# Squares of a norm kept in the wide buffer and summed on VectorE, first products in groups of three outputs

## The chip, the cores and the metric

The kernel runs on one core of a Trainium2 chip. The metric is the device time of one execution in microseconds (us); the figure quoted is the median of three runs. The core has five engines that run their own instruction streams and wait for one another by semaphores: TensorE (PE) multiplies matrices into eight PSUM banks, VectorE (DVE) and ScalarE (ACT) do elementwise work, GpSimd (POOL) does a little of it too, and SyncE (SP) issues transfers. The profile shows the clock that TensorE was granted, as a share of its full 2.4 GHz; its other level is 1.2 GHz, 0.5 in the profile.

## The reference

The program is two transformer blocks of two layers each, 512 tokens of 1024 features in float32. Layers of the first block mix (three attentions side by side), attend to a memory and end in a gated feed-forward; each of the three parts has a norm ahead of it and one behind it. Layer 0 of the second block mixes by a dilated attention and a linear recurrence, layer 1 by window means ("pool mixer"); both then attend to a memory with a norm per head and end in a squared-ReLU feed-forward.

```python
def rmsnorm(x, g):
    xf = x.astype(jnp.float32)
    y = xf * lax.rsqrt(jnp.mean(xf * xf, axis=-1, keepdims=True) + EPS)
    return (y * g.astype(jnp.float32)).astype(x.dtype)

for l in range(DEPTH):                                  # first block
    h = rmsnorm(x, g_mix_pre[l]);  ... three attentions ...
    x = x + rmsnorm(mix, g_mix_post[l])
    xo = cross_attention(rmsnorm(x, g_x_pre[l]), rmsnorm(mem, g_x_mem[l]), w_xq[l], w_xkv[l], w_xo[l])
    x = x + rmsnorm(xo, g_x_post[l])
    gate, up = jnp.split(rmsnorm(x, g_ffn_pre[l]) @ w_ffn_in[l], 2, axis=-1)
    x = x + rmsnorm((jax.nn.silu(gate) * up) @ w_ffn_out[l], g_ffn_post[l])
for l in range(DEPTH):                                  # second block
    h = rms_norm(x, mix_norm_g[l])
    x = x + (mixer_attn_rglru(h, ...) if l % 2 == 0 else pool_mixer(h, ...))
    x = x + memory_xattn(rms_norm(x, xattn_norm_g[l]), mem_n, ...)
    x = x + sq_relu_mlp(rms_norm(x, mlp_norm_g[l]), mlp_w1[l], mlp_w2[l])
```

## The kernel before

x stands in SBUF with features on the partitions: `xT[:, c, :]` is chunk c of 8, 128 features by 512 tokens. A product walks **tiles** of weights. A tile is loaded by SP into `stage`, ACT rounds it to `w_hi` (L1191), DVE takes the rest as `w_lo` (L1505), and PE multiplies each 128x128 block three times, hi by hi, hi by lo and lo by hi (L1033, L1034, L1036), 512 tokens wide. The input has the same two halves: `in_hi` by ACT (L1224), `in_lo` by DVE (L1533). A tile holds up to 1024 columns of weights: in a group of four outputs it is two chunks of features by four outputs, 24 matmuls. Splitting runs three tiles ahead (`AHEAD`): while PE does tile i, ACT and DVE split tile i+3.

A **norm ahead of a product** is not applied to the input. The product begins on the unscaled x, and its banks are scaled by the factor of each token (`rstd`) when they leave PSUM. The factor comes from eight squared chunks: ACT squares chunk c (L1210), the first into `sq_sum`, the others into one of two `squares` slots; chunks 1 to 5 are added to `sq_sum` by POOL (L2113) and chunks 6 and 7 by DVE (L1516). Then come the **roots**: PE sums over the features with a vector of ones (L1057, 8 small matmuls), ACT takes the root (L1314), DVE the reciprocal (L1561) and four diagonal matrices (L1551); then the **rows**: PE spreads the diagonals over the partitions (L1071) and ACT copies that to `rstd` (L1323). `run_product` asks for the roots after tile 2 of the first product and for the rows after the first output of tile 3, so the other outputs of tile 3 follow the rows.

Behind a part of the first block stands a **post-norm** whose factor scales `wide` (the part's output, held in SBUF): for each chunk DVE multiplies `wide` by it (`apply`, L1541) and adds it to x (L1544), and ACT and DVE make `in_hi`, the square and `in_lo` of the next pre-norm (`chunk`). In the second block DVE adds straight to x (L1664 or L1667).

The steps are one list, written out in program order by `Schedule`; each engine does its part of every step in that order and waits by semaphores. So where a step stands in the list sets what an engine's queue holds ahead of it. In the pool mixer (`pool_mixer`) a job on the memory (`mem_job`: squares, eight parts `mem_lo` at L1805, tiles of the key product) is advanced step by step between the window sums (`pool_h` L2058, `pool_sum` L2066, `pool_out` L2075, `pool_lo` L2086). In the query product of the memory attention `with_head_norms` starts a norm over each pair of heads when its last bank has left (squares by ACT, sums L1571, roots L1582, diagonals, scalings L1592). In `attention_and_lru` the first four outputs of the product `rg` carry a convolution on DVE as they leave (L1598, L1768, three of L1772).

The order on an engine comes from these lines:

```python
            if norm and n == 2:
                self.roots(norm)
            if norm and n == 3 and part[0] == 0:
                continue
```

Of the kernel before, what the change touches and what calls it, by code (L numbers as in the profile page):

```python
# [45 lines left out]
AHEAD = SPLITS - 1  # L46

# [12 lines left out]
SWA_FEATURES = [((C_SQ + 64 * j, 64), (C_SQ + 64 * (j + 4), 64)) for j in range(4)] + chunk_columns(C_SK, 1)  # L60
MIX_VALUES = ((C_AV, 256), (C_SV, 128))
# [12 lines left out]
class Product:  # L74
# [3 lines left out]
    def __init__(self, key, weights, layer, k, outs, src, data, leave, width=S, k0=0, src0=0, group=4, blocks=0, per=2,  # L78
# [12 lines left out]
        else:  # L91
            self.n_out = len(outs)
            for gi, (m0, g) in enumerate(pieces(len(outs), group)):
# [41 lines left out]
class Schedule:  # L135
# [35 lines left out]
    def product(self, p, banks=None, cut=None, norm=None):  # L171


        for n, tile in enumerate(p.tiles):
# [4 lines left out]
            if cut and n in cut:  # L179
                parts = [range(outs[a], outs[a] + m) for a, m in cut[n]]  # L180
            for part in parts:
                for m in part if tile["c"] == 0 else ():
                    self.held[self.take(("out", p.key, m), p.bank_freed(m), banks)] = True
                self.step("product", tile, part)
                if tile["last"]:
                    if norm and part[0] == 0:
                        self.rows(norm)
                    self.step("leave", tile, part)
                for m in part if tile["last"] else ():
                    self.held[self.bank[("out", p.key, m)]] = False  # L190
                yield n, part

    def run_product(self, p, norm=None, beside=None, banks=None, cut=None, after=None):

        n = 0
        if norm:
            first = p.tiles[3]
            cut = {3: [(0, 1), (1, first["g"] - 1)]}
        for n, part in self.product(p, banks, cut, norm):
            if norm and n == 2:  # L200
                self.roots(norm)
            if norm and n == 3 and part[0] == 0:
                continue
            if after:
                after(n, part)
            if beside:
                next(beside, None)
# [3 lines left out]
    def run(self, r, chunks, width, tok, rows, adders, gain=None, x=None):  # L211
        self.runs[r] = dict(width=width, tok=tok, rows=rows, gain=gain, x=x, chunks=chunks, previous=self.last_run,
                            adders=adders)
        self.last_run = r
        for c in range(1, chunks):
# [8 lines left out]
    def pre_norm(self, r, gain, x):  # L224
        self.run(r, KD, S, "rstd_tok", "rstd", ["pool"] * 6 + ["dve"] * 2, gain, x)
# [18 lines left out]
    def post_norm(self, r, n, gain, x, x_new, after):  # L244
# [6 lines left out]
        for c in range(KD + 1):  # L251
# [4 lines left out]
            if c == 2:  # L256
                self.fill_all()

# [106 lines left out]
    def with_head_norms(self, p, norm, norms):  # L365
# [3 lines left out]
        def after(n, part):  # L369
# [4 lines left out]
            if part[-1] in norms and p.tiles[n]["last"]:  # L374
                f = self.head_norm(norms[part[-1]])
                next(f)
                followers.append(f)
# [21 lines left out]
def latents(s, l):  # L399
# [15 lines left out]
    for n, part in s.product(q, (6, 7), cut):  # L415
        heads(part[0] - 1)
        yield
    kv = Product(("kv_up", l), "mla_w_kv_up", l, 1, ((0, 512),), ("lat", l), "in", "kv_up", src0=2, blocks=TB, per=1)
    for n, part in s.product(kv, (6, 7), cut):
        heads(TB + part[0] - 1)  # L420
# [22 lines left out]
def mix(s, l, norm, x):  # L443
    s.phase()
    beside = position_tables(s) if l == 0 else iter(())
    diff = Product(("diff", l), "w_in", l, KD, DIFF_FEATURES, norm, "in", "mix_qk", norm=norm)
# [8 lines left out]
    swa = Product(("swa", l), "w_in", l, KD, SWA_FEATURES, norm, "in", "mix_qk", group=2, norm=norm, half=len(DIFF_FEATURES))  # L455
# [3 lines left out]
    s.attend(Attend(("diff_a", l), "diff", units, 2, ("left_v", (vals.key, TB - 1)), l), 5)  # L459
# [8 lines left out]
    s.attend(Attend(("swa_a", l), "swa", units, 2, ("left_v", (swa.key, len(SWA_FEATURES) - 1)), l), 14)  # L468
# [28 lines left out]
def add_to_x(s, p, n):  # L497

    for tile, part in s.product(p, cut={7: [(m, 1) for m in range(4)]}):
# [3 lines left out]
        if tile == 7:  # L503
            for c in {4: (4,), 5: (5,), 7: (6, 7)}.get(part[0], ()):
                s.step("chunk", n, c, i - 1 if c < 6 else i)


def cross(s, which, l, norm, x, next_gain, post_gain=None):
    w_q, w_o = (("w_xq", "w_xo"), ("xa_w_q_2", "xa_w_o_2"))[which]
    s.phase()  # L510
    q = Product(("xq", which, l), w_q, l, KD, chunk_columns(0, KD), norm, "in", "xq", norm=norm, made=which)
# [30 lines left out]
def ffn(s, l, norm, x, next_n, next_gain):  # L542
    s.phase()
    post = ("post", 1, l, "ffn")
    for half, (a0, n) in enumerate(FF_HALVES):
        made = ("h", 1, l, half)
        p = Product(("ffn_in", l, half), "w_ffn_in", l, KD, ffn_columns(a0, n), norm, "in", "gate_up", norm=norm, made=made,
                    after=s.last_tile() if half else None)
# [1787 lines left out]
```

## Time and profile before

| | |
|---|---|
| runs | 3255.20, 3266.82, 3274.15 us, median 3266.82 us |
| profiled execution | 3254.77 us, span 3253.5 us |
| mean granted clock of TensorE | 0.947 of full speed |
| busy | PE 3058.5 us (94%), DVE 1646.1 (51%), ACT 1254.6 (39%), POOL 128.4 (4%) |
| chain that ended last | PE 81%, DVE 11%, ACT 4%, issue 2% |

A view of the trace by time lists instructions of one engine with their start, their duration and, in brackets, the idle time ahead of them with what ended it. A matmul of 512 columns is listed with its whole latency; the pace is the distance of two starts. The view of waits sums the idle time of an engine by what ended it. The table by stretches gives busy times and the granted clock of a span of time.

### The profile page before, as it was taken

What the parts mean: (1) busy time and instruction counts of PE and PEld (TensorE: products, weight loads), DVE (VectorE), ACT (ScalarE), POOL (GpSimd) and SP (SyncE); (2) the same over time, 40 slices, a digit from 0 to 9 for tenths busy, and PEclk for the clock granted to TensorE, in tenths of its full rate; (3) what the DMA queues carried; (4) which work ended last, traced back from release to release, by engine and by line L of the source; (5) the groups of instructions that cost most, each with busy time, mean ns of one, the idle gap of its engine ahead of it and who ended that gap; (6) DMA issues with size and microseconds to landing.
All of it is one profiled execution on the core that took longest, in us unless ns stands there. A gap on an engine that the chain in (4) does not pass through costs nothing.

```text
span 3253.5 us, 35390 instructions
## 1 busy us (share of the span) xinstructions
PE 3058.5 (94%) x14000; PEld 2470.9 (76%) x14000; DVE 1646.1 (51%) x2781; ACT 1254.6 (39%) x2072; POOL 128.4 (4%) x116
## 2 busy tenths in 40 slices
PE   7998999999989999899999898999999987999999
PEld 6766877788867778777888676777888875788887
DVE  6653465533456454646334577554534457554342
ACT  4555434322244454343222454433423333343141
POOL 1001000000010000000000100000000002000000
PEclk8988999999988799999999898999999987999999
DMA  3102321223221113212332132321233232123222
GB/s 123 33 26 77 115 68 52 91 97 97 91 71 46 36 46 110 84 52 78 97 97 97 58 104 72 108 87 39 91 103 94 94 105 85 39 78 104 97 92 84
DMA packets 78357, 261.99 MB, mean 81 GB/s; under 512 B 8944, under 2 KB 15472, under 8 KB 77552
## 3 DMA queue, kind: packets, MB, share of 16 engines
q1 hardware_dynamic: 77472, 258.25, 24.8%
q8 instruction: 111, 1.82, 0.2%
q10 hardware_dynamic: 720, 1.48, 0.1%
q14 instruction: 54, 0.44, 0.0%
HBM read 257.59 MB, written 2.10 MB: 80 GB/s over the span
## 4 chain that ended last, share of the span: by engine, by line
PE 81%; DVE 11%; ACT 4%; issue 2%; DMA 1%; POOL 0%; DVEq 0%; ACTq 0%; SPq 0%; POOLq 0%
PE bank L1033 21%; PE bank L1036 20%; PE bank L1034 20%; PE bank L1148 5%; PE bank L1164 4%; PE bank L1155 2%; DVE xT L1544 2%; PE bank L1028 2%; DVE w_lo L1505 2%; PE bank L1030 2%; PE bank L1029 2%; PE bank L1071 1%; PE bank L1057 1%; DVE in_lo L1533 1%; DVE wide L1541 1%
## 5 line engine op out<-in xcount | busy, mean ns | idle before, releaser
L1505 DVE TENSOR_TENSOR w_lo<-stage,w_hi 128x1024 fp32r<-128x1024 f32 (+3 forms) x480 | 579.2, 1214 | 977.9 <-ACT w_hi L1191 976.0
L1033 PE MATMUL bank<-in_hi,w_hi 128*128 128x512 f32 (+1 forms) x2400 | 942.6, 393 | 27.6 <-DVE w_lo L1505 11.0
L1036 PE MATMUL bank<-in_lo,w_hi 128*128 128x512 f32 (+1 forms) x2400 | 930.7, 388 | 20.7 <-DVE in_lo L1533 13.8
L1034 PE MATMUL bank<-in_hi,w_lo 128*128 128x512 f32 (+1 forms) x2400 | 927.6, 386 | 0.0
L1191 ACT ACTIVATE w_hi<-stage 128x1024 fp32r<-128x1024 f32 (+3 forms) x480 | 492.7, 1035 | 1007.7 <-PE bank L1036 938.7
L1033 PEld LDWEIGHTS bank<-in_hi,w_hi 128*128 128x128 f32 x2400 | 462.0, 193 | 126.0 <-issue 20.9
L1036 PEld LDWEIGHTS bank<-in_lo,w_hi 128*128 128x128 f32 x2400 | 459.5, 191 | 119.7 <-DVE in_lo L1533 22.9
L1034 PEld LDWEIGHTS bank<-in_hi,w_lo 128*128 128x128 f32 x2400 | 461.3, 192 | 91.9 <-issue 4.2
L1033 PE MATMUL bank<-h_hi,w_hi 128*128 128x512 f32 x864 | 340.8, 394 | 0.0
L1036 PE MATMUL bank<-h_lo,w_hi 128*128 128x512 f32 x864 | 339.8, 393 | 0.0
L1034 PE MATMUL bank<-h_hi,w_lo 128*128 128x512 f32 x864 | 337.7, 391 | 0.0
L2113 POOL TENSOR_TENSOR sq_sum<-sq_sum,squares 128x512 f32<-128x512 f32 (+1 forms) x82 | 105.5, 1286 | 2686.7 <-ACT squares L1210 2683.2
L1036 PEld LDWEIGHTS bank<-h_lo,w_hi 128*128 128x128 f32 x864 | 162.2, 188 | 38.5
L1034 PEld LDWEIGHTS bank<-h_hi,w_lo 128*128 128x128 f32 x864 | 162.2, 188 | 37.6
L1033 PEld LDWEIGHTS bank<-h_hi,w_hi 128*128 128x128 f32 x864 | 162.3, 188 | 35.2
L1407 ACT ACTIVATE turned<-bank 128x256 f32<-128x256 f32 (+2 forms) x208 | 97.1, 467 | 224.3 <-PE bank L1155 224.0
L1155 PEld LDWEIGHTS bank<-ident,exps 128*128 128x128 f32 x584 | 74.3, 152 | 118.7 <-issue 65.8
L1155 PE MATMUL bank<-ident,exps 128*128 128x128 f32 x584 | 114.6, 306 | 27.4 <-ACT turned L1407 11.0
L1148 PE MATMUL bank<-qk 32*128 32x512 f32 (+6 forms) x288 | 118.7, 629 | 10.3 <-DVE stats L1856 5.2
L1224 ACT ACTIVATE in_hi<-xT,gains 128x512 fp32r<-128x512 f32 x88 | 63.3, 720 | 132.7 <-DVE xT L1544 91.0
L1426 ACT ACTIVATE exps<-exps,stats 128x512 f32<-128x512 f32 (+3 forms) x144 | 90.2, 627 | 39.5 <-DVE stats L1872 19.9
L1028 PE MATMUL bank<-w_hi,in_hi 128*128 128x512 f32 (+2 forms) x248 | 94.9, 383 | 2.7 <-DVE qk L1616 1.8
(261 smaller groups left out, 3141.6 us busy)
## 6 DMA issues: line engine op xcount, KB each, us to landing
stage<-weights_dram SPq DMA_DIRECT2D x446, 512.0 KB, 3.5
mem_stage<-memT_dram SPq DMA_DIRECT2D x48, 128.0 KB, 2.5
stage<-weights_dram SPq DMA_DIRECT2D x16, 256.0 KB, 2.5
stage<-weights_dram SPq DMA_DIRECT2D x10, 384.0 KB, 3.0
stage<-weights_dram SPq DMA_DIRECT2D x8, 416.0 KB, 3.1
xT<-xT_dram SPq DMA_DIRECT2D x4, 512.0 KB, 7.6
v_mem<-memT_dram SPq DMA_DIRECT2D x2, 1024.0 KB, 4.8
outT_dram<-xT SPq DMA_DIRECT2D x2, 1024.0 KB, 5.3
```

What stands on the lines that cost most here:

```text
L1028: pe.engine.matmul(out, src_hi[:, p.src0 + c, rows], hi[:, j, :], start=first, stop=False)
L1033: pe.engine.matmul(out, hi[:, j, cols], src_hi[:, p.src0 + c, 0:p.width], start=first, stop=False)
L1034: pe.engine.matmul(out, lo[:, j, cols], src_hi[:, p.src0 + c, 0:p.width], start=False, stop=False)
L1036: mm = pe.engine.matmul(out, hi[:, j, cols], src_lo[:, p.src0 + c, 0:p.width], start=False, stop=last)
L1148: mm = pe.engine.matmul(bank[:, 0:u["width"]], q, keys, start=o == 0, stop=o == len(operands) - 1)
L1155: mm = pe.engine.transpose(bank[:, b * P:(b + 1) * P], exps[:, slot, b * P:(b + 1) * P], t.ident[:, :])
L1164: mm = pe.engine.matmul(bank[:, at:at + v.shape[-1]], turned[:, k % 2, b * P:(b + 1) * P], v, start=b == 0, stop=b == len(values) - 1)
L1191: act.engine.activation(t.w_hi[:, i % SPLITS, 0:n], t.stage[:, s, 0:n], ACT.Copy).then_inc(act.up(sig.w_hi, i), 1)
L1407: act.engine.activation(turned[:, j % 2, 0:w], t.bank[schedule.bank[("turned", a.key, j)]][:, 0:w], ACT.Copy).then_inc(act.up(sig.turn_cop ...
L1426: act.engine.activation(e, e, ACT.Exp, bias=stats[:, neg, c + m:c + m + 1], scale=1.0, accum_out=stats[:, den, c + m:c + m + 1]).then_inc( ...
L1505: dve.engine.tensor_tensor(t.w_lo[:, r, 0:n], t.stage[:, s, 0:n], t.w_hi[:, r, 0:n].bitcast(F32), ALU.subtract).then_inc(dve.up(sig.w_lo, ...
L2113: pool.engine.tensor_tensor(total, total, t.squares[:, schedule.square_slot[(r, c)][0], 0:run["width"]], ALU.add).then_inc(pool.up(sig.add ...
```

## The change

- The squares of a pre-norm's chunks 1 to 7 go to `t.wide[:, c, :]`, whose chunk has just been read, in place of the two `squares` slots. POOL adds none of them; DVE adds all seven in one new step `adds` that stands behind the last `chunk` step and ahead of the product. Post-norms keep slots and POOL.
- The first product behind a norm begins with two groups of three outputs (`group=(3, 3, ...)`), a tile of 768 columns and 18 matmuls. Roots are asked before its tile 6, the third of the second group; rows behind tile 6. The banks of the first group leave only then (`waiting`).
- In `mix` six outputs (the four of the difference attention and two of the sliding one) are made by the first product, three in the background of the attention in place of five; 48 matmuls a layer move. The background is filled four times there, not five.
- In the pool mixer the memory job is advanced eight steps ahead of the roots and one between roots and rows; before it was none and two.

```diff
+NORM_TILE = 6
+FIRST_FEATURES, OTHER_FEATURES = (DIFF_FEATURES + SWA_FEATURES)[0:6], (DIFF_FEATURES + SWA_FEATURES)[6:9]
...
+            if norm and n == NORM_TILE:
+                self.roots(norm)
             for part in parts:
...
                 self.step("product", tile, part)
+                if norm and n == NORM_TILE:
+                    self.rows(norm)
                 if tile["last"]:
-                    if norm and part[0] == 0:
-                        self.rows(norm)
-                    self.step("leave", tile, part)
...
+                    waiting.append((tile, part))
+                left = []
+                while waiting and not (norm and n < NORM_TILE):
+                    from_tile, outs = waiting.pop(0)
+                    self.step("leave", from_tile, outs)
...
     def pre_norm(self, r, gain, x):
-        self.run(r, KD, S, "rstd_tok", "rstd", ["pool"] * 6 + ["dve"] * 2, gain, x)
+        self.run(r, KD, S, "rstd_tok", "rstd", ["dve"] * KD, gain, x, in_wide=True)
...
             if c == 2:
                 self.fill_all()
+        self.step("adds", n)
...
-    diff = Product(("diff", l), "w_in", l, KD, DIFF_FEATURES, norm, "in", "mix_qk", norm=norm)
+    diff = Product(("diff", l), "w_in", l, KD, FIRST_FEATURES, norm, "in", "mix_qk", norm=norm, group=(3, 3))
...
+    for _ in range(8):
+        next(memory, None)
     s.roots(norm)
-    next(memory, None)
     next(memory, None)
     s.rows(norm)
...
+    def adds(r):
+        for c in range(1, KD):
+            add_squares(r, c)
...
-        add_squares(n, c - 1)
...
-    def chunk(n, c, after):
-        add_squares(n, c)
```

How the order of the instructions moves is shown at three places. The names in it are those of the buffers above; the lines of the changed kernel stand some 14 to 17 lower.

First, DVE at the norm ahead of the first feed-forward, from the last `in_lo` on. Before:

```order
L1533 SCALAR_TENSOR_TENSOR in_lo<-xT,gains,in_hi 128x512 x2
L1516 TENSOR_TENSOR sq_sum<-sq_sum,squares 128x512
L1505 TENSOR_TENSOR w_lo<-stage,w_hi 128x1024 x3
L1516 TENSOR_TENSOR sq_sum<-sq_sum,squares 128x512
L1561 RECIPROCAL rstd_tok<-root_tok 128x4
L1551 TENSOR_SCALAR diagonal<-ident,rstd_tok 128x128 x4
```

The change:

```order
L1550 SCALAR_TENSOR_TENSOR in_lo<-xT,gains,in_hi 128x512 x2
L1530 TENSOR_TENSOR sq_sum<-sq_sum,wide 128x512 x7
L1518 TENSOR_TENSOR w_lo<-stage,w_hi 128x768 x5
L1518 TENSOR_TENSOR w_lo<-stage,w_hi 128x1024
L1578 RECIPROCAL rstd_tok<-root_tok 128x4
L1567 TENSOR_SCALAR diagonal<-ident,rstd_tok 128x128 x4
```

The adds stand in one block ahead of the first w_lo, which belongs to tile 3, and the reciprocal behind six splits in place of three.

Second, DVE at the start of the pool mixer, from the adds to the first window sum. Before:

```order
L1516 TENSOR_TENSOR sq_sum<-sq_sum,squares 128x512 x2
L1561 RECIPROCAL rstd_tok<-root_tok 128x4
L1551 TENSOR_SCALAR diagonal<-ident,rstd_tok 128x128 x4
L1805 SCALAR_TENSOR_TENSOR mem_lo<-mem_stage,gains,mem_hi 128x256 x2
L2058 SCALAR_TENSOR_TENSOR h_82<-xT,gains,rstd 128x512
```

The change:

```order
L1530 TENSOR_TENSOR sq_sum<-sq_sum,wide 128x512 x7
L1822 SCALAR_TENSOR_TENSOR mem_lo<-mem_stage,gains,mem_hi 128x256 x8
L1518 TENSOR_TENSOR w_lo<-stage,w_hi 128x1024 x2
L1657 TENSOR_TENSOR kT<-bank,mem_rstd_21 128x256 x2
L1518 TENSOR_TENSOR w_lo<-stage,w_hi 128x1024
L1578 RECIPROCAL rstd_tok<-root_tok 128x4
L1567 TENSOR_SCALAR diagonal<-ident,rstd_tok 128x128 x4
L1518 TENSOR_TENSOR w_lo<-stage,w_hi 128x1024
L1657 TENSOR_TENSOR kT<-bank,mem_rstd_21 128x256 x2
L2075 SCALAR_TENSOR_TENSOR h_82<-xT,gains,rstd 128x512
```

All eight parts of the memory and four tiles of its keys stand ahead of the first window sum now, where two parts stood.

Third, DVE at the end of the query product of the memory attention. Before:

```order
L1551 TENSOR_SCALAR diagonal<-ident,head_roots 128x128 x4
L1592 SCALAR_TENSOR_TENSOR qT<-qT,gains,bank 128x512 x4
L1505 TENSOR_TENSOR w_lo<-stage,w_hi 128x1024 x2
L1598 TENSOR_TENSOR qT<-bank,rstd 128x512 x4
L1571 TENSOR_TENSOR head_sq<-head_sq 128x512 x2
L1582 RECIPROCAL head_roots<-root_tok 128x8
```

The change:

```order
L1518 TENSOR_TENSOR w_lo<-stage,w_hi 128x1024
L1615 TENSOR_TENSOR qT<-bank,rstd 128x512 x2
L1567 TENSOR_SCALAR diagonal<-ident,head_roots 128x128 x4
L1609 SCALAR_TENSOR_TENSOR qT<-qT,gains,bank 128x512 x4
L1588 TENSOR_TENSOR head_sq<-head_sq 128x512 x2
L1599 RECIPROCAL head_roots<-root_tok 128x8
```

The diagonals and scalings of the first pairs of heads now stand between the last outputs' leaving and the sums of the last heads' squares.

## Rows read from the trace of the kernel before

**Rows 1.** The page: busy time, share of the span and instructions of engines.

```profile
PE 3058.5 (94%) x14000; PEld 2470.9 (76%) x14000; DVE 1646.1 (51%) x2781; ACT 1254.6 (39%) x2072; POOL 128.4 (4%) x116
```

**Rows 2.** Waits of PE: line, what it waited for, us in total, times, longest.

```profile
PE bank L1057 <- DVE sq_sum L1516: 35.5, 14, 6.0
```

**Rows 3.** By time, PE at five pre-norms: start, us, instruction, idle before.

```profile
436.69 1.84 PE L1057 MATMUL bank<-ones,sq_sum 128*128 128x1 f32 x8 [3.09 <-DVE sq_sum L1516]
...
582.88 1.83 PE L1057 MATMUL bank<-ones,sq_sum 128*128 128x1 f32 x8 [3.24 <-DVE sq_sum L1516]
...
968.50 1.02 PE L1057 MATMUL bank<-ones,sq_sum 128*128 128x1 f32 x8 [1.58 <-DVE sq_sum L1516]
...
1343.02 1.05 PE L1057 MATMUL bank<-ones,sq_sum 128*128 128x1 f32 x8 [2.54 <-DVE sq_sum L1516]
...
1487.99 1.02 PE L1057 MATMUL bank<-ones,sq_sum 128*128 128x1 f32 x8 [2.22 <-DVE sq_sum L1516]
...
1874.87 1.84 PE L1057 MATMUL bank<-ones,sq_sum 128*128 128x1 f32 x8 [5.96 <-DVE sq_sum L1516]
```

**Rows 4.** By time, the pace of PE ahead of the wait at 582.88.

```profile
576.51 0.39 PE L1036 MATMUL bank<-in_lo,w_hi 128*128 128x512 f32 x1
576.74 0.40 PE L1033 MATMUL bank<-in_hi,w_hi 128*128 128x512 f32 x1
```

**Rows 5.** By time, DVE from the post-norm's chunks to the roots there.

```profile
572.48 1.80 DVE L1544 TENSOR_TENSOR xT<-xT,wide 128x512 f32<-128x512 f32 x1
...
575.67 0.69 DVE L1544 TENSOR_TENSOR xT<-xT,wide 128x512 f32<-128x512 f32 x1
576.28 1.63 DVE L1533 SCALAR_TENSOR_TENSOR in_lo<-xT,gains,in_hi 128x512 fp32r<-128x512 f32 x2
...
578.63 3.50 DVE L1505 TENSOR_TENSOR w_lo<-stage,w_hi 128x1024 fp32r<-128x1024 f32 x3
582.05 0.68 DVE L1516 TENSOR_TENSOR sq_sum<-sq_sum,squares 128x512 f32<-128x512 f32 x1
```

**Rows 6.** Groups by line and shape: instructions, busy us, mean ns, idle before.

```profile
L2113 POOL TENSOR_TENSOR sq_sum<-sq_sum,squares 128x512 f32<-128x512 f32 x68 | 95.3, 1401 | 2470.5 <-ACT squares L1210 2468.3
...
L1544 DVE TENSOR_TENSOR xT<-xT,wide 128x512 f32<-128x512 f32 x48 | 60.3, 1257 | 5.2
...
L1505 DVE TENSOR_TENSOR w_lo<-stage,w_hi 128x768 fp32r<-128x768 f32 x10 | 9.4, 952 | 5.4 <-ACT w_hi L1191 5.4
```

**Rows 7.** Table by stretches: length, busy of each engine, PEclk, DMA share, GB/s.

```profile
582.70:589.60 6.90, 6.72 (x18) 5.04 (x19) 2.22 (x7) 1.59 (x3) 0.00 (x0) 0.51 0.60 202
610.00:936.00 326.00, 324.33 (x1416) 265.35 (x1414) 131.54 (x152) 100.23 (x124) 5.18 (x4) 1.00 0.29 95
```

**Rows 8.** By time, DVE in the first product of all, behind its roots.

```profile
46.43 0.95 DVE L1505 TENSOR_TENSOR w_lo<-stage,w_hi 128x768 fp32r<-128x768 f32 x1
```

**Rows 9.** By time, the product with a convolution: DVE, then PE behind it.

```profile
1881.29 0.69 DVE L1598 TENSOR_TENSOR rg<-bank,rstd 128x512 f32<-128x512 f32 x1 [2.02 <-ACT rstd L1323]
...
1884.84 0.69 DVE L1598 TENSOR_TENSOR rg<-bank,rstd 128x512 f32<-128x512 f32 x1
...
1907.89 0.47 PE L1048 MATMUL bank<-xc_hi,w_hi 128*128 128x512 f32 x1 [1.47 <-DVE xc_lo L1789]
```

**Rows 10.** By time, first memory attention: PE's roots of the norm and of the heads.

```profile
2158.76 0.95 PE L1057 MATMUL bank<-ones,sq_sum 128*128 128x1 f32 x8
...
2194.01 3.55 PE L1057 MATMUL bank<-ones,head_sq 128*128 128x1 f32 x16 [2.22 <-DVE head_sq L1571]
```

**Rows 11.** By time, DVE there: the scaling of two pairs of chunks of the heads.

```profile
2180.05 2.72 DVE L1592 SCALAR_TENSOR_TENSOR qT<-qT,gains,bank 128x512 f32<-128x512 f32 x4 [3.08 <-PE bank L1071]
```

**Rows 12.** By time, DVE in the pool mixer.

```profile
2640.48 1.48 DVE L1516 TENSOR_TENSOR sq_sum<-sq_sum,squares 128x512 f32<-128x512 f32 x2
...
2648.22 0.75 DVE L2058 SCALAR_TENSOR_TENSOR h<-xT,gains,rstd 128x512 f32<-128x512 f32 x1 [2.07 <-ACT rstd L1323]
...
2656.57 0.97 DVE L1805 SCALAR_TENSOR_TENSOR mem_lo<-mem_stage,gains,mem_hi 128x256 fp32r<-128x256 f32 x2 [1.46 <-ACT mem_hi L1355]
```

More of the change, by code:

```diff
@@ L184, in product, with run @@
                 self.step("product", tile, part)
+                if norm and n == NORM_TILE:
+                    self.rows(norm)
                 if tile["last"]:
[L186 to L203 removed]
+                    waiting.append((tile, part))
[3 more added lines that the diff above has]
+                    self.step("leave", from_tile, outs)
+                    left += outs
+                    for m in outs:
+                        self.held[self.bank[("out", p.key, m)]] = False
+                yield n, left
+    def run_product(self, p, norm=None, beside=None, banks=None, cut=None, after=None):
+        for n, left in self.product(p, banks, cut, norm):
             if after:
[L205 removed]
+                after(left)
             if beside:
                 next(beside, None)
[L211 removed]
+    def run(self, r, chunks, width, tok, rows, adders, gain=None, x=None, in_wide=False):
         self.runs[r] = dict(width=width, tok=tok, rows=rows, gain=gain, x=x, chunks=chunks, previous=self.last_run,
[L213 removed]
+                            adders=adders, in_wide=in_wide)
         self.last_run = r
[L215 removed]
+        for c in range(1, chunks) if not in_wide else ():
             b = self.square_turn % 2
@@ L367, in with_head_norms, with after @@
         followers, due = [], []
-        def after(n, part):
+        def after(left):
             nonlocal due
@@ L373, in after @@
                     followers.remove(f)
[L374 to L377, printed above, removed]
+            for m in left:
+                if m in norms:
+                    f = self.head_norm(norms[m])
+                    next(f)
+                    followers.append(f)
             due = list(followers)
@@ L497, in add_to_x @@
 def add_to_x(s, p, n):
-    for tile, part in s.product(p, cut={7: [(m, 1) for m in range(4)]}):
+    for tile, left in s.product(p, cut={7: [(m, 1) for m in range(4)]}):
         i = s.last_tile()
@@ L503, in add_to_x @@
         if tile == 7:
-            for c in {4: (4,), 5: (5,), 7: (6, 7)}.get(part[0], ()):
+            for c in {4: (4,), 5: (5,), 7: (6, 7)}.get(left[0], ()):
                 s.step("chunk", n, c, i - 1 if c < 6 else i)
+    s.step("adds", n)
 def cross(s, which, l, norm, x, next_gain, post_gain=None):
@@ L576, in relu_mlp @@
             last = {t: [(m, 1) for m in range(4)] for t, tile in enumerate(p.tiles) if tile["last"]}
-            for tile, part in s.product(p, cut=last):
-                if p.tiles[tile]["last"]:
-                    s.step("chunk", next_n, part[0], after)
+            for tile, left in s.product(p, cut=last):
+                for m in left:
+                    s.step("chunk", next_n, m, after)
+            s.step("adds", next_n)
         else:
@@ L599, in window @@
                     gain=("od_scale_2", 2 * g), x_old=x, x_new=new, half=2 * g)
-        for tile, part in s.product(p, cut={0: [(0, 1), (1, 1)]}):
-            if part[0]:
+        for tile, left in s.product(p, cut={0: [(0, 1), (1, 1)]}):
+            if left[0]:
                 for c in (2 * g, 2 * g + 1):
@@ L707, in build @@
         s.step("chunk", n, c, None)
+    s.step("adds", n)
     for l in range(DEPTH):
@@ L1204, in square @@
             out = t.sq_sum[:, 0:run["width"]]
+        elif run["in_wide"]:
+            out = t.wide[:, c, :]
         else:
@@ L1556, in roots @@
         blocks = run["width"] // P
-        add_squares(r, run["chunks"] - 1)
+        if not run["in_wide"]:
+            add_squares(r, run["chunks"] - 1)
         tok = t.factors(run)[0]
```

36 lines of the change are left out of this document (20 added, 16 removed).

## The prediction

> **What bounds the kernel now.** I read the busy times first, then the waits of PE, then the stretches around single norms by time. PE is busy 94% of the span, DVE 51%, POOL 4% [rows 1], so the end is set by PE, and a change counts where PE stands still or runs at the lower clock. Among PE's waits the largest group is for `sq_sum` at the roots: 35.5 us in 14 waits [rows 2]. Six of them, from the pre-norms behind post-norms, are shown: 3.09, 3.24, 1.58, 2.54, 2.22 and 5.96, together 18.6 us [rows 3]. The clock adds to that: behind the wait at 582.88 it is 0.51 for 6.9 us, the level of 1.2 GHz, while the long stretch of products from 610 to 936 has 1.00 [rows 7]. Half of 6.9, about 3.4 us, is lost so. The roots at 436.69, 582.88 and 1874.87 took 1.83 to 1.84 us, at the lower level; those behind the shorter waits at 968.50, 1343.02 and 1487.99 took 1.02 to 1.05, at full clock [rows 3].
>
> Why PE waits is seen on DVE. In the post-norm's chunks one operation in each of five chunks takes 1.80 us in place of 0.69 [rows 5]; each stands beside an add of POOL. Over all 48 operations of L1544 the mean is 1.257 us [rows 6]: an excess of 48 x 0.57 = 27 us, some 4.5 us a post-norm. Behind the last `in_lo` DVE then has an add, three splits of 3.50 us together and the last add, and PE's roots start 0.15 us after that [rows 3, 5].
>
> **The change, part by part.**
>
> *Norms behind post-norms, six.* Worked at 582.88. The last `in_lo` ends at 577.91, the roots start 4.97 us later [rows 3, 5]. POOL's five adds go; with them DVE's chunks become 5 x 1.1 = 5.5 us shorter here, 4.5 on the mean. But seven adds now stand ahead of the first split. Two adds took 1.48 us [rows 12], so seven take 6 x 0.79 + 0.69 = 5.4, and the split of tile 3, 768 wide, 0.95 [rows 6]: PE gets tile 3 6.3 us after the last `in_lo`, and has no tile left to do meanwhile, for tiles 0 to 2 are 54 matmuls where they were 72. The pace is 0.23 us [rows 4], so 18 matmuls are 4.1 us still to do. Each norm: -4.5 + 6.3 - 4.97 + 4.1 = **+0.9 us**; with 5.5 saved it is -0.1. The wait for the sum is gone, but a wait for `w_lo` of about 4 us takes its place. Six norms: +5.6, or -0.6 where all save 5.5. Where the old wait was short (968.50, 1487.99) the clock stayed full; a new one of 4 us is longer than the 3.09 that cost the clock at 436.69, so up to 2 x 3.4 = 6.8 comes on top. Ends -0.6 and +12.4; I take **+6**, the middle.
>
> *The first product of all.* The same block of adds comes ahead of tiles 3 and 4, and DVE's position tables, which ran behind the roots until the split at 46.43 [rows 8], now stand between splits and ahead of the reciprocal. The old wait and what the tables hold up are of one size; I take **0**, ends -4 and +4, a wait like most of those in [rows 3].
>
> *Moved outputs of `mix`.* 48 matmuls a layer, 48 x 0.23 = 11 us, go from the attention's background to the first product. PE does them in either place; at 94% busy [rows 1] there is little idle time that they filled. **0**, ends -4 and +4 for both layers.
>
> *The recurrence's product.* The first four outputs carry a convolution; one with its leaving takes 1884.84 - 1881.29 = 3.55 us of DVE [rows 9], four 14.2. Before, the rows came after 78 of 192 matmuls, 114 or 26 us ahead of the end; now after 126, 66 or 15 us ahead. So DVE has 11 us less cover, and it was late already: PE waited 1.47 us for `xc_lo` [rows 9]. Ends 0, if idle time of DVE in between takes it all, and +8; I take **+4**.
>
> *Memory attention, twice.* Here the norm's roots start without a wait [rows 10], and the seven adds, 5.4 us, just fit ahead of tile 3: 0. But the heads' first norm begins later, so four scalings, 2.72 us [rows 11], and four diagonals stand ahead of the last heads' sums, for which PE waited 2.22 us already [rows 10]. Ends 0 and 3.5 each, nearest the scalings less some overlap: 2 each, **+4**.
>
> *Feed-forward of the second block, twice.* Also no wait before, the adds fit: 0.
>
> *Pool mixer.* Now seven adds, all eight `mem_lo` and three tiles of keys stand ahead of the roots. The first window sum ran at 2648.22, 6.3 us after the adds; the last `mem_lo` ended at 2657.5, after a wait for ACT's half [rows 12]; they can hardly come sooner. Behind that come three splits (1.2 us each), two copies and the 6.3 us of roots: the first sum at about 2669, **21 us** later. Most of what is brought forward had to be done anyway and now no longer stands between the sums; if all of it is won back, and POOL's adds beside the sums vanish, it is -3. Ends -3 and +21; nearer the lower, since the moved work is the same: **+6**.
>
> **Sum.** 6 + 0 + 0 + 4 + 4 + 0 + 6 = +20 us. The profiled execution took 3254.77 us, so 3275 in its frame. It is the fastest of what is shown; the median of the runs, 3266.82, lies 12 us above, and I put the forecast on the median: **3287 us**, +0.6%.
>
> **A rule of the skill against the row.** An operation of DVE beside an add of POOL lost 1.1 us [rows 5], while the add itself takes 1.40 on the mean [rows 6]. The Trainium skill, "SBUF — State Buffer", section "SBUF: two separate sides", has the pair of ports that both engines share as an exclusive lock: whichever starts first keeps it for its whole instruction and the other is blocked fully, where a DVE operation reads two inputs from SBUF. By that, removing five adds would give DVE 5 x 1.40 = 7 us a norm and not 4.5, and the sum would be 6 x 2.5 = 15 us lower, 3272. The trace agrees with a block, but the length measured is 1.1; I go by it.
>
> **The rivals.** *A, the waits go without a successor.* The adds could overlap with PE if ACT or the chunks release PE later than I think, so that tile 3's split is there in time. It decides from the point at which the last `in_lo` comes 4 us earlier relative to PE's third tile. Price: the six waits 18.6, the clock at three of them 3 x 3.4 = 10.2, and a part of the other 17 us of `sq_sum` waits [rows 2]: some -40 us, 3227; with half of that 3247. For it: the waits are real and the largest group. Against: the splits of tile 3 stand behind the adds on the same engine. Chance **0.22**, of that a good half nearer to 3247.
>
> *B, an even trade.* Each norm is worth -0.1 as at 582.88, the pool mixer's moved work is won back, the tails fit: about +2 us, 3269. For it: at 582.88 that is what comes out, and PE's work is the same. Chance **0.23**.
>
> *C, the longer block.* A removed add gives DVE 1.40 us and not 1.1, because the queue behind it also slips; 15 us less than my sum, 3272. Against it the 1.80 of the row, five times. Chance **0.10**. It is the rule above as a mechanism of this kernel; the Trainium skill's page named there is where the full length comes from.
>
> *The forecast*, slower: **0.45**, with a range of its own of 3283 to 3312, the upper end where the pool mixer's 21 us and most of the clock's come.
>
> **How the numbers follow.** About 0.5%, 16 us, is what a measurement of this kernel can tell from no change; so faster is below 3250, slower above 3283. A is faster, 0.22; B and C lie within, 0.33; the forecast is slower, 0.45. The range goes from 3240, which leaves out the half of A that is nearer to 3227 (0.1), to 3312, above which 0.1 is left if the ends of several terms come together.
>
> **What would show it.** Right: at 582.88 no wait of PE for `sq_sum`, but one of about 4 us of tile 3's matmuls for `w_lo`, behind seven adds in a row; DVE's xT adds all near 0.69; half clock for some 7 us behind those waits; the first window sum of the pool mixer some 20 us after its adds; a wait for `xc_lo` of 5 us. Wrong: no wait at tile 3, so that the adds were covered; or the window products starting no later than before; or an attention that gets longer or shorter by over 4 us from the moved outputs.

## The result, and the profile after

The changed kernel takes 3300.11 us (median of 4 runs, 3293.82 to 3303.52), the kernel before 3261.01 us in the same comparison: a ratio of 1.0114, 95% interval 1.0073 to 1.0155. It is slower by 1.1%, some 37 us. The profiled execution has a span of 3297.4 us, 43.9 more than before, at a mean granted clock of 0.943.

The page of the changed kernel, busy times, answers to [rows 1]; the waits of PE (line, what it waited for, us in total, times, longest) answer to [rows 2]:

```profile
PE 3068.6 (93%) x14000; PEld 2478.8 (75%) x14000; DVE 1643.4 (50%) x2863; ACT 1259.6 (38%) x2094; POOL 42.5 (1%) x56
```

```profile
PE bank L1044 <- DVE w_lo L1518: 50.0, 9, 10.7
PE bank L1082 <- DVE diagonal L1567: 25.7, 23, 3.0
...
PE bank L1068 <- DVE sq_sum L1530: 7.6, 4, 2.3
...
PE bank L1059 <- DVE xc_lo L1806: 5.5, 1, 5.5
...
PE bank L1044 <- DVE kT L1729: 4.0, 2, 2.0
```

The waits for the sum of squares fell from 35.5 to 7.6 us, as the change is built to do; what is left stands at post-norms, which it leaves alone. In their place stand 50.0 us of waits for `w_lo`; before, that same pair (L1033 for L1505) had one wait, at the start of the program:

```profile
PE bank L1033 <- DVE w_lo L1505: 11.0, 1, 11.0
```

Of the 50.0 us the start has 10.7, the first product of all 5.7 in two waits, and the six norms below 33.6. Two small rows belong to the change too: the wait for `xc_lo` is 5.5 us where it was 1.47 [rows 9], and two waits of 2.0 us for `kT` are new. L1729 empties a bank of the squared-ReLU product; `kT` is the name of the memory that it writes to.

The six norms of [rows 3], by time on PE: the matmul that opens tile 3, with the idle time ahead of it.

```profile
445.65 0.80 PE L1044 MATMUL bank<-in_hi,w_hi 128*128 128x512 f32 x1 [5.77 <-DVE w_lo L1518]
...
592.00 0.80 PE L1044 MATMUL bank<-in_hi,w_hi 128*128 128x512 f32 x1 [4.54 <-DVE w_lo L1518]
605.75 0.94 PE L1068 MATMUL bank<-ones,sq_sum 128*128 128x1 f32 x8
...
978.02 0.79 PE L1044 MATMUL bank<-in_hi,w_hi 128*128 128x512 f32 x1 [4.79 <-DVE w_lo L1518]
...
1359.70 0.80 PE L1044 MATMUL bank<-in_hi,w_hi 128*128 128x512 f32 x1 [5.95 <-DVE w_lo L1518]
...
1504.79 0.80 PE L1044 MATMUL bank<-in_hi,w_hi 128*128 128x512 f32 x1 [5.43 <-DVE w_lo L1518]
...
1894.54 0.79 PE L1044 MATMUL bank<-in_hi,w_hi 128*128 128x512 f32 x1 [7.14 <-DVE w_lo L1518]
```

Where PE waited 3.09, 3.24, 1.58, 2.54, 2.22 and 5.96 us for the sum, it now waits 5.77, 4.54, 4.79, 5.95, 5.43 and 7.14 for a split. The roots behind the second (605.75) start without a wait. DVE at that norm shows what the split stood behind; it answers to [rows 5]:

```profile
583.46 0.69 DVE L1560 TENSOR_TENSOR xT<-xT,wide 128x512 f32<-128x512 f32 x1
584.07 1.63 DVE L1550 SCALAR_TENSOR_TENSOR in_lo<-xT,gains,in_hi 128x512 fp32r<-128x512 f32 x2
585.62 5.46 DVE L1530 TENSOR_TENSOR sq_sum<-sq_sum,wide 128x512 f32<-128x512 f32 x7
591.00 2.69 DVE L1518 TENSOR_TENSOR w_lo<-stage,w_hi 128x768 fp32r<-128x768 f32 x3
```

Seven adds, 5.46 us, and only then the splits. Tile 3 starts at 592.00, 6.30 us after the last `in_lo` (584.07 + 1.63 = 585.70). DVE's own chunks became shorter: the group of L1560 is the group of L1544 in [rows 6], 1257 ns on the mean there, and 693 here:

```profile
L1530 DVE TENSOR_TENSOR sq_sum<-sq_sum,wide 128x512 f32<-128x512 f32 x84 | 58.0, 691 | 7.8 <-DVE sq_sum L1530 0.5
L1560 DVE TENSOR_TENSOR xT<-xT,wide 128x512 f32<-128x512 f32 x48 | 33.2, 693 | 5.9 <-DVE wide L1557 0.9
```

The clock follows the wait as in [rows 7]. In the table by stretches (length, busy time of each engine, PEclk, DMA share, GB/s) the 6.8 us behind the wait have 0.78, which is a part at 1.2 GHz, and the next 21 us full clock:

```profile
592.00:598.80 6.80, 6.80 (x24) 5.53 (x25) 2.72 (x4) 1.70 (x2) 0.00 (x0) 0.78 0.69 207
598.80:620.00 21.20, 21.20 (x96) 16.97 (x94) 8.74 (x14) 7.01 (x9) 0.00 (x0) 1.00 0.31 95
```

Two norms whose short wait had left the clock full lose it now. First the stretches behind the waits at 968.50 and 1487.99 in the kernel before, then those behind the waits at 978.02 and 1504.79 in the changed one:

```profile
968.50:975.40 6.90, 6.84 (x31) 5.18 (x32) 3.77 (x9) 1.60 (x3) 0.00 (x0) 1.00 0.60 211
1488.00:1494.90 6.90, 6.81 (x31) 5.18 (x32) 4.11 (x9) 3.73 (x5) 0.00 (x0) 1.00 0.63 226
```

```profile
978.00:984.90 6.90, 6.88 (x18) 5.44 (x19) 2.66 (x3) 0.84 (x1) 0.00 (x0) 0.56 0.64 199
1504.80:1511.70 6.90, 6.90 (x20) 5.50 (x21) 1.86 (x3) 0.97 (x2) 0.00 (x0) 0.64 0.58 190
```

To find where the 43.9 us come from, the starts of instructions that both kernels have are set against each other: first scores, first operations of a post-norm, first addition to x, and so on. Each number is what a stage adds to the distance from the kernel before, in us, read from one profile of each kernel. The last columns are kernels of the next section.

| stage, ends at (before, us) | changed | spread adds | old memory order | POOL's adds | moved outputs alone | put together |
|---|---|---|---|---|---|---|
| mix, layer 0: first scores (63.8) | +12.6 | +9.3 | +14.2 | +13.3 | +9.2 | +2.3 |
| rest of mix 0 (409.3) | -1.1 | -2.8 | -7.7 | -8.6 | -4.1 | +0.3 |
| cross attention 0 (555.4) | +1.8 | -6.3 | +0.4 | -0.4 | -0.3 | -6.4 |
| feed-forward 0 (941.8) | -0.5 | -6.1 | -0.3 | +1.2 | 0.0 | -6.3 |
| mix, layer 1: first scores (993.8) | +14.2 | +6.4 | +13.0 | +12.6 | +11.5 | +1.1 |
| rest of mix 1 (1314.3) | -7.0 | -1.7 | -2.8 | -7.8 | -2.4 | +0.1 |
| cross attention 1 (1460.5) | +0.6 | -5.8 | +0.5 | -1.4 | 0.0 | -6.8 |
| feed-forward 1 (1844.5) | +3.2 | -3.8 | +2.3 | +2.0 | +2.5 | -3.9 |
| recurrence and its attention (2117.7) | +6.0 | +0.9 | +5.5 | +6.1 | +7.1 | +0.7 |
| memory attention 0 (2260.5) | -1.5 | -0.2 | -1.1 | -1.3 | +0.1 | +0.1 |
| squared ReLU 0 (2639.6) | +1.7 | +3.3 | +3.4 | +3.6 | 0.0 | +1.5 |
| pool mixer, last window (2742.4) | +7.2 | +4.6 | +0.3 | +8.1 | -0.5 | -2.3 |
| memory attention 1 (2870.9) | +3.0 | -0.4 | +0.6 | -0.5 | -0.9 | -2.0 |
| squared ReLU 1 (3247.9) | +3.7 | +3.6 | +3.7 | +3.6 | 0.0 | 0.0 |

In the rests of the mixes and in the recurrence's attention profiles of equal code differ by up to 7 us, and with them the granted clock there; a single such number says little. The other rows repeat within 1 to 3 us. A column's sum can also miss the timed difference: the profile of the kernel before (3254.77 us) is near the fastest of its runs, and that of the moved outputs alone (3276.89) is the slowest of its ten.

### The profile page after: what moved, and what is told of

Read it like the earlier page. It is cut to its first block, busy times and chain, and to the rows that moved or that the text cites. A ratio compares the mean times of both kernels' runs of the same rounds, so it can differ in the third digit from the quotient of the medians.

```text
span 3297.4 us, 35480 instructions
## 1 busy us (share of the span) xinstructions
PE 3068.6 (93%) x14000; PEld 2478.8 (75%) x14000; DVE 1643.4 (50%) x2863; ACT 1259.6 (38%) x2094; POOL 42.5 (1%) x56
## 4 chain that ended last, share of the span: by engine, by line
PE 80%; DVE 12%; ACT 4%; issue 2%; DMA 1%; POOL 0%; DVEq 0%; ACTq 0%; SPq 0%; POOLq 0%
PE bank L1044 21%; PE bank L1047 20%; PE bank L1045 20%; PE bank L1159 4%; PE bank L1175 4%; PE bank L1166 2%; PE bank L1039 2%; PE bank L1041 2%; PE bank L1040 2%; DVE sq_sum L1530 1%; PE bank L1082 1%; PE bank L1068 1%; DVE xT L1560 1%; DVE w_lo L1518 1%; DVE in_lo L1550 1%
## 5 line engine op out<-in xcount | busy, mean ns | idle before, releaser
L1518 DVE TENSOR_TENSOR w_lo<-stage,w_hi 128x1024 fp32r<-128x1024 f32 (+2 forms) x502 | 575.7, 1155 | 1000.3 <-ACT w_hi L1202 999.8
L1202 ACT ACTIVATE w_hi<-stage 128x1024 fp32r<-128x1024 f32 (+2 forms) x502 | 497.3, 999 | 1053.3 <-PE bank L1047 907.2
L1166 PE MATMUL bank<-ident,exps 128*128 128x128 f32 x584 | 118.1, 313 | 33.7 <-DVE exps L1904 13.3
L1175 PE MATMUL bank<-vals,turned 128*128 128x64 f32 x576 | 93.3, 311 | 0.2
```

What stands on the lines that cost most here:

```text
L1166: mm = pe.engine.transpose(bank[:, b * P:(b + 1) * P], exps[:, slot, b * P:(b + 1) * P], t.ident[:, :])
L1175: mm = pe.engine.matmul(bank[:, at:at + v.shape[-1]], turned[:, k % 2, b * P:(b + 1) * P], v, start=b == 0, stop=b == len(values) - 1)
L1202: act.engine.activation(t.w_hi[:, i % SPLITS, 0:n], t.stage[:, s, 0:n], ACT.Copy).then_inc(act.up(sig.w_hi, i), 1)
L1518: dve.engine.tensor_tensor(t.w_lo[:, r, 0:n], t.stage[:, s, 0:n], t.w_hi[:, r, 0:n].bitcast(F32), ALU.subtract).then_inc(dve.up(sig.w_lo, ...
```

## The experiments

The theory (S) was that the block of seven adds ahead of tile 3's split gives back at each norm what the change wins there, and that the moved outputs, the memory order of the pool mixer and late leaving cost a little beside. Rivals: that the groups of three cost whatever the order (G), that POOL's blocking of DVE was the larger matter (P), and that the moved outputs are a loss of their own (M).

**Adds between the splits.** The changed kernel, its adds handed out behind product steps; the steps `adds` behind the chunks go, the pool mixer keeps its block.

```diff
+ADDS = {0: (1, 2), 1: (3, 4), 2: (5, 6), 3: (7,)}
...
                 self.step("product", tile, part)
+                if norm and n in ADDS:
+                    self.step("adds", norm, ADDS[n])
```

> The changed kernel with its seven adds not in one block: two each behind the product steps of tiles 0, 1 and 2 and one behind tile 3, so that the splits of tiles 3 to 6 stand between them; the pool mixer keeps its block. Theory S (the block of adds ahead of tile 3's split is what the norms lost): PE's waits for w_lo at the norms, 50 us in all in the changed kernel of which 11 are the start, nearly vanish, the clock stays full behind most of them, and the time falls by 25 to 40 us against the changed kernel, to about 3262 to 3275, near the kernel before. Theory G (the groups of three, with their late roots and held banks, cost whatever the order of the adds): waits move to the roots or to the leaving of banks, and less than 10 us is won.

Measured: 3252.62 us, ratio to the kernel before 0.9979 (0.9965 to 0.9993), some 44 us below the changed kernel by the two ratios. That is more than expected. DVE of this kernel by time at the same norm, one split and two adds by turns:

```profile
572.88 0.96 DVE L1517 TENSOR_TENSOR w_lo<-stage,w_hi 128x768 fp32r<-128x768 f32 x1 [0.50 <-ACT w_hi L1201]
573.76 1.48 DVE L1529 TENSOR_TENSOR sq_sum<-sq_sum,wide 128x512 f32<-128x512 f32 x2
575.15 0.95 DVE L1517 TENSOR_TENSOR w_lo<-stage,w_hi 128x768 fp32r<-128x768 f32 x1
576.02 1.48 DVE L1529 TENSOR_TENSOR sq_sum<-sq_sum,wide 128x512 f32<-128x512 f32 x2
```

and its PE: the roots come with no idle time ahead of them, at full clock (0.95 us where [rows 3] had 1.83).

```profile
587.05 0.95 PE L1067 MATMUL bank<-ones,sq_sum 128*128 128x1 f32 x8
```

The waits for `w_lo` go from 50.0 to 15.2 us, of which the start has 10.5. In the table the four stages with a norm behind a post-norm and no attention trouble (cross and feed-forward of both layers) go from +5.1 to -22.0 us. So S holds and G falls for these: with the splits in time, the late roots of the second group cost nothing there, and the intended gain is real, 22 us at four norms. The two rows of first scores hold another 11 us of the difference to the changed kernel.

**Memory order of the pool mixer.**

```diff
-    for _ in range(8):
-        next(memory, None)
     s.roots(norm)
+    next(memory, None)
     next(memory, None)
     s.rows(norm)
```

> The changed kernel with the memory job of the pool mixer in its old place (roots first, then one step, one step, rows). Theory S, as it was predicted, has the order of the memory work as a cost of about 6 us there: that stage, 7.5 us longer in the changed kernel's trace, becomes 1 to 3 us longer than before (the five further adds on DVE, 4 us, stay). Rival: the order is neutral, since the work is the same, and the 7.5 us come from the adds and from the norm behind; the stage then stays 5 us longer or more. Other stages do not move.

Measured: the pool mixer adds 0.3 us where the changed kernel adds 7.2. In the changed kernel DVE reads, by time:

```profile
2670.24 5.46 DVE L1530 TENSOR_TENSOR sq_sum<-sq_sum,wide 128x512 f32<-128x512 f32 x7
...
2686.70 1.03 DVE L1822 SCALAR_TENSOR_TENSOR mem_lo<-mem_stage,gains,mem_hi 128x256 fp32r<-128x256 f32 x2 [2.46 <-ACT mem_hi L1368]
...
2699.02 0.75 DVE L2075 SCALAR_TENSOR_TENSOR h<-xT,gains,rstd 128x512 f32<-128x512 f32 x1 [1.07 <-ACT rstd L1336]
```

and with the old order:

```profile
2667.57 5.46 DVE L1529 TENSOR_TENSOR sq_sum<-sq_sum,wide 128x512 f32<-128x512 f32 x7
...
2679.30 0.75 DVE L2074 SCALAR_TENSOR_TENSOR h<-xT,gains,rstd 128x512 f32<-128x512 f32 x1 [2.06 <-ACT rstd L1335]
```

The first window sum comes 28.8 us after the adds begin in the one and 11.7 in the other. Of these 17 us some 10 are won back later in the stage, 7 are not. The five more adds on DVE cost next to nothing on balance: 0.3 us where 1 to 3 were expected, a difference no larger than what a row repeats to. The span of this kernel, from its one run, is 3285.4 us, 12.0 below that of the changed one; 6.9 of these lie in the pool mixer, 2.6 ahead of it and 2.4 behind, in stages of equal code.

**POOL's adds, from the wide buffer.**

```diff
-        self.run(r, KD, S, "rstd_tok", "rstd", ["dve"] * KD, gain, x, in_wide=True)
+        self.run(r, KD, S, "rstd_tok", "rstd", ["pool"] * 6 + ["dve"] * 2, gain, x, in_wide=True)
...
+    def chunk(n, c, after):
+        add_squares(n, c)
...
```

> The changed kernel with chunks 1 to 5 added by POOL again, from the wide buffer; DVE's block has two adds. Theory S: DVE's chunks get their 1.1 us each back as a loss (5.5 us a norm), the block loses five adds (4 us), so the norms come out between 0 and 2 us slower than in the changed kernel: POOL's part by itself is nearly neutral. Theory P (POOL's blocking of DVE was the larger cost, and taking it away the gain of the change): 4 us or more slower at each of six norms, 25 us in all.

Measured: 3285.62 us in one run; the four cross and feed-forward stages add 1.4 us together, where the changed kernel has 5.1. POOL's adds stretch DVE as before, in the groups of this kernel (mean ns):

```profile
L2131 POOL TENSOR_TENSOR sq_sum<-sq_sum,wide 128x512 f32<-128x512 f32 x60 | 85.0, 1416 | 1773.6 <-ACT wide L1223 1772.0
```

```profile
L1560 DVE TENSOR_TENSOR xT<-xT,wide 128x512 f32<-128x512 f32 x48 | 57.3, 1193 | 5.2
```

The sign differs from what S expected (0 to 2 us slower a norm; it is 0.9 us faster), but the kernel with the old memory order, whose code is the changed kernel's in these stages, has 2.9, so that the difference is 0.4 to 0.9 us a norm, within what the rows repeat to. P as it was put falls: POOL's blocking is worth no more than the adds cost DVE in one block. POOL's blocking shows in another wait. In this kernel PE waits 24.8 us for `w_lo` where the changed one has 50.0, but more for `in_lo`; first the row of the changed kernel, then of this one:

```profile
PE bank L1047 <- DVE in_lo L1550: 7.9, 12, 1.1
```

```profile
PE bank L1047 <- DVE in_lo L1550: 25.1, 18, 2.2
```

Set beside the spread adds (-22.0 at the four stages, late roots and groups of three in both), this also says what taking the adds from POOL is worth once they stand in no block: some 23 us at most, since this kernel still has two adds of DVE ahead of its splits. What the late roots add at these norms was not separated: no run has all adds on DVE, spread, with roots behind tile 2 there. The nearest is mix of layer 1 in the put together kernel below, which gains nothing (+1.1).

**The moved outputs alone,** in the kernel before.

```diff
-    diff = Product(("diff", l), "w_in", l, KD, DIFF_FEATURES, norm, "in", "mix_qk", norm=norm)
+    diff = Product(("diff", l), "w_in", l, KD, FIRST_FEATURES, norm, "in", "mix_qk", norm=norm)
...
-    s.attend(Attend(("diff_a", l), "diff", units, 2, ("left_v", (vals.key, TB - 1)), l), 5)
+    s.attend(Attend(("diff_a", l), "diff", units, 2, ("left_v", (vals.key, TB - 1)), l), 4)
```

> The kernel before with the moved outputs alone: six outputs in the first product of each mix (groups of four and two), three in the background of the attention. As predicted: the same within 4 us, since PE does the 48 matmuls a layer in either place. Theory M, from the changed kernel's trace, in which the two mixes are 11.4 and 7.2 us longer: the attention does not give back what the first product takes, because PE waits there for softmax anyway and its clock falls when it has less to do; 8 to 15 us slower for both layers.

Measured: 3273.02 us, ratio 1.0041 (1.0028 to 1.0053): 13 us slower. M holds, and the prediction's 0 with ends of 4 us does not. The table by stretches of the difference attention in layer 1 says why, first of the kernel before, then of this one:

```profile
993.80:1093.20 99.40, 93.28 (x462) 70.29 (x463) 62.56 (x175) 52.30 (x102) 0.00 (x0) 0.90 0.11 36
```

```profile
1010.10:1106.20 96.10, 88.19 (x414) 67.07 (x415) 58.80 (x170) 50.47 (x100) 0.00 (x0) 0.82 0.10 29
```

48 matmuls less, and the stage is 3.3 us shorter, not 11: what is left has a granted clock of 0.82 in place of 0.90. This is not one profile's accident. From the first scores to the first of the next attention, the six profiled kernels with moved outputs have 98.0 to 99.5 us in layer 1 at clocks of 0.81 to 0.83; the three without have 101.5 to 102.0 us at 0.90. So the clock falls when this work leaves; by what rule is not shown. In layer 0 this kernel's attention gave back all of it at first (92.3 us in place of 102.7, clock 0.87 and 0.88), and a later part of the mix lost 6 us; that part varies between profiles of equal code, and over the nine kernels layer 0 scatters more (94.3 to 99.1 us with moved outputs, 100.5 to 104.8 without), so where layer 0 stands is not settled. The timed ratio covers both.

**A smaller third group** in the first squared-ReLU product, with spread adds and the old memory order.

```diff
-                    after=s.last_tile() if half else None, group=4 if half else (3, 3, 4, 4, 2))
+                    after=s.last_tile() if half else None, group=4 if half else (3, 3, 2, 4, 4))
```

> The changed kernel with spread adds, the memory job in its old place, and the first squared-ReLU product in groups of 3, 3, 2, 4 and 4 outputs in place of 3, 3, 4, 4 and 2, so that the third group needs two banks and not four while the first group's banks leave late. Bank theory (PE's wait of 2.0 us for a leaving at the start of the third group, and what follows it, is what makes these two stages 2 to 4 us longer): both stages lose 2 us or more of it, and the pool mixer's 4.7 us go with the order: in all 8 to 11 us below the kernel with spread adds alone, about 3242 to 3246. Rival: the stages are longer because splits and adds of the norm hold DVE up; then they stay 3 us longer each and only the pool mixer's part comes back.

Measured: 3243.52 us, ratio 0.9946 (0.9929 to 0.9964). The two squared-ReLU stages go from +3.3 and +3.6 to -0.6 and -0.3 us, and the pool mixer from +4.6 to -0.2 with the old order. In the changed kernel PE stands, at the start of the third group of the first such product:

```profile
2354.29 0.50 PE L1044 MATMUL bank<-in_hi,w_hi 128*128 128x512 f32 x1 [2.00 <-DVE kT L1729]
```

That wait is for a bank that L1729 empties: six are held for the first two groups and two by roots and rows, the first group leaves only behind tile 6, and four new outputs want banks at tile 8. With two new outputs it is gone. The bank theory held; G has its part here.

**Put together.** Spread adds and late roots only behind post-norms and where banks allow (cross and feed-forward of the first block, the recurrence's product); mix and the rest of the second block in groups of four with roots behind tile 2, all adds on DVE; no moved outputs, memory job in its old place.

```diff
+        norm_tile, plan = (NORM_TILE, ADDS) if p.late else (3, p.adds)
...
-    diff = Product(("diff", l), "w_in", l, KD, FIRST_FEATURES, norm, "in", "mix_qk", norm=norm, group=(3, 3))
+    diff = Product(("diff", l), "w_in", l, KD, DIFF_FEATURES, norm, "in", "mix_qk", norm=norm, adds={0: (1, 2, 3, 4), 1: (5, 6, 7)})
...
+                s.step("adds", n, (c - 1,))
```

> A version put together from what the stages showed. Groups of three with late roots and spread adds only where a post-norm stands ahead (cross attention and feed-forward of the first block, the recurrence's product); mix and all of the second block behind it as before (groups of four, roots behind tile 2, no moved outputs, memory job in its old place), with all adds on DVE: there chunk by chunk, in mix behind the splits of tiles 3 and 4. Theory S with the other terms as read (moved outputs 13 us, pool mixer 7, bank waits of the squared-ReLU products 3.5 each): the four norms keep the 22 us that spreading won against the kernel before, and nothing is given back elsewhere; 20 to 28 us faster than before, about 3232 to 3239. If instead part of the gain of the spread adds came from stages that now go back to the old order (theory G reversed), it stays at 5 to 12 us.

Measured: 3237.41 us, ratio 0.9924 (0.9911 to 0.9938), 25 us faster than before. The four cross and feed-forward stages have -23.4 us. One new wait is left: the roots of the first product of all are now asked behind a step of the position tables, and PE stands 10.1 us at the rows.

```profile
41.73 2.07 PE L1089 MATMUL bank<-diagonal,ones 128*128 128x512 f32 x2 [10.11 <-DVE diagonal L1574]
```

**Roots ahead of the tables,** shown against the put together version.

```diff
-            if norm and n == norm_tile:
+            if norm and p.late and n == norm_tile:
                 self.roots(norm)
...
+                if norm and not p.late and n == norm_tile - 1:
+                    self.roots(norm)
                 yield n, left
```

> The put-together version with the roots of mix and of the second block asked directly behind tile 2, so that in the first product of all the reciprocal and the diagonals stand ahead of DVE's sixteen position-table operations and not behind them. In the put-together version PE waits 10.1 us there for the diagonals. Theory S: that wait shrinks to 3 us or less, the first stage ends 5 to 8 us earlier, and the time is about 3226 to 3233. Rival: the tables are only put off, and the wait comes back at the next split or at the first scores; then the first scores start within 2 us of where they did, and the time stays at 3237.

Measured: 3229.26 us, ratio 0.9909 (0.9887 to 0.9931), some 30 us faster than before; its interval overlaps that of the put together version. The wait is 0.62 us:

```profile
32.47 1.12 PE L1091 MATMUL bank<-diagonal,ones 128*128 128x512 f32 x2 [0.62 <-DVE diagonal L1576]
...
43.49 0.69 PE L1048 MATMUL bank<-w_hi,in_hi 128*128 128x384 f32 x1 [3.68 <-DVE qk L1642]
```

The first scores start 4.6 us earlier than without it, a little under the 5 to 8 expected: part of the wait, 3.68 us, comes back at the next product, for a bank whose leaving now stands behind the tables. This version beats both kernels.

## Why the prediction was right, and which terms were off

The direction, the mechanism at the norms and the range were right: 3300 lies in 3240 to 3312, and slower was the likeliest case. The size was off, +20 forecast and +37 measured by the ratio. Of these 37 the moved outputs, put at 0, are some 13; what is left, some 24 us if the effects add (an estimate), is near the forecast, so the direction did not hang on that miss. That the rest comes so near +20 is in part luck: the squared-ReLU stages (+5.4 for 0) and the memory attentions (+1.5 for +4) miss in opposite directions. Step by step:

- *Norms behind post-norms, +6.* Right in its working. PE's wait at 582.88's norm was put at about 4 us and was 4.54; tile 3 was to come 6.3 us after the last `in_lo` and came 6.30; the operations of L1560 are all near 0.69; the adds were put at 5.4 and took 5.46. The clock was to be lost at 968.50 and 1487.99, and fell from 1.00 to 0.56 and 0.64; at 582.88 the half clock is shorter than the 7 us named (0.78 where it was 0.51). Cross and feed-forward of both layers add 1.8, -0.5, 0.6 and 3.2 us, 5.1 together where 0.9 each makes 3.6; the two other norms stand in stages with moved outputs or an attention and can't be read alone. That the cause is the block ahead of tile 3's split is shown by the spread adds, which turn these four into -22.0.
- *Moved outputs, 0 with ends of 4.* This step failed. "PE does them in either place; at 94% busy there is little idle time that they filled" was argued from a mean over the span and took no account of the clock. Alone, the move costs 13 us: in the second difference attention 3.3 of 11 us come back, and the clock falls from 0.90 to 0.82.
- *Feed-forward of the second block, 0.* Failed too: +1.7 and +3.7, by a wait for banks that the prediction did not look for. It asked only whether the adds fit, and they do.
- *The recurrence's product, +4.* PE's wait for `xc_lo` is 5.47 us where 5 was named. The stage with its norm and its attention adds 6.0, but the moved outputs alone, whose code here is that of the kernel before, have +7.1 there, so the size can't be read from it. With spread adds the wait stays and the stage adds 0.9, so the wait does not come from the block of adds; the late leaving is what is left, and undoing it alone was not tried.
- *Memory attention, twice, +4.* It came to -1.5 and +3.0, and to -1.1 and +0.6 in the kernel with the old memory order: PE's last roots of the heads wait 2.75 us where they waited 2.22 [rows 10], so the scalings in the way cost some 0.5 us, and the stages do not get longer by it. Mis-sized, nearer to its lower end.
- *Pool mixer, +6.* The first window sum was put 21 us later and came 20.8 later (2699.02 for 2648.22, less the 30.0 that the rows above the stage add up to); the stage adds 7.2, and the memory order alone accounts for 6.9 of it.
- *First product, 0.* The first scores come 12.6 us later in the changed kernel, of which the 48 moved matmuls are 11 by the pace; alone, the move makes it 9.2.

Rival A had the mechanism of the better version, not of this kernel: the waits for the sum do go, with 4.7 us of waits for `w_lo` behind the start in their place, once tile 3's split is there in time, and then the four norms win 22 us. Rival B fits two of the four stages (-0.5 and 0.6). Rival C asked for 1.40 us back for each removed add; the rows give 1257 - 693 = 564 ns for each of the 48 operations of L1544, and the group of `in_lo`, 849 ns on the mean before and 749 after, 100 ns for each of 88; together 36 us for 60 adds, 0.6 us each. Not every add meets an operation of DVE that it can hold up.

The prediction set the 1.1 us of [rows 5] against the exclusive lock that the Trainium skill's page "SBUF — State Buffer", section "SBUF: two separate sides", describes, by which the engine that starts first keeps the shared ports for its whole instruction; it took the row for a shorter block. Read by time, the trace of the kernel before agrees with the lock. First POOL, then DVE:

```profile
423.12 1.49 POOL L2113 TENSOR_TENSOR sq_sum<-sq_sum,squares 128x512 f32<-128x512 f32 x1 [0.20 <-ACT squares L1210]
...
562.87 1.28 POOL L2113 TENSOR_TENSOR sq_sum<-sq_sum,squares 128x512 f32<-128x512 f32 x1 [1.90 <-ACT squares L1210]
```

```profile
424.09 1.06 DVE L1544 TENSOR_TENSOR xT<-xT,wide 128x512 f32<-128x512 f32 x1
...
562.90 1.79 DVE L1544 TENSOR_TENSOR xT<-xT,wide 128x512 f32<-128x512 f32 x1
```

The first of these DVE operations starts 0.97 us into an add, the second 0.03 us into one, and both end some 0.55 us after it (425.15 for 424.61, 564.69 for 564.15); the whole operation takes 0.69 where no add runs. All 25 operations of L1544 and all 11 of `in_lo` (L1533) that start inside an add end so. An addition with one operand in a bank (L1667, at 2141.63) starts 0.10 us into an add and takes its 0.68 us all the same. The 1.1 us is thus what was left of an add of 1.28 us when DVE came, less some 0.14 us. The 1.40 is a mean over adds of which some were held up by DVE in turn, like the one at 958.73 with 1.84 us. So 7 us a norm is not what the lock gives here, and 1.1 was the right term for the sum.

## What to carry to other kernels

A wait on an in-order queue is not removed by moving work off one engine when the same work lands, in one piece, ahead of what the next wait needs: look in the order of instructions for what stands directly behind a moved block, and hand the block out between those. Work that fills the gaps of an attention can be worth more than its idle time says: here the granted clock of what was left fell from 0.90 to 0.82. Price its removal by the stage's own clock, not by the mean busy share. When a product's leaving is put off, count the banks at the start of the group after next.

## What was not expected of the hardware

The difference attention with 48 matmuls fewer ran at a granted clock of 0.82 where it had 0.90, and gave back 3.3 us of 11. An operation of VectorE with two operands in SBUF that comes inside an add of GpSimd ends 0.55 us after that add, whether it came 0.03 or 0.97 us into it. The part of the mix between its latent products and its post-norm differs by up to 7 us between profiles of kernels whose code is equal there; what sets it is open.
